# A width-31 convolution regrouped to 16 time phases x 8 channels, with Silu behind the relayout, channel sums on four column strips and gates computed as columns

## The chip, the cores and the metric

The kernel runs on the eight cores of one Trainium2 chip. Each core takes 2048 of the 16384 rows, with 32 rows ahead of them for the convolutions, and no core waits for another. The metric is the device time of the slowest core, in microseconds (us). A core has TensorE (PE in the profile, with its weight loads as PEld), VectorE (DVE), ScalarE (ACT), GpSimd (POOL) and SyncE (SP); SyncE and GpSimd issue the transfers, which 16 DMA engines carry out.

## What is computed

One block with two sub-layers. The change lies in mixer A of the first: a gated linear unit, a causal depthwise convolution over 31 steps, a LayerNorm over the channels, Silu, and a product. It also touches how the two gates (1 + gate) come about.

```python
mod = silu(c) @ w_ada + b_ada                  # one row of 6 x 1024
shift1, scale1, gate1, shift2, scale2, gate2 = split(mod, 6)
h = layernorm(x) * (1 + scale1) + shift1       # (16384, 1024)
a_val, a_gate, b_gb, b_gc, b_x, g_a, g_b = split(h @ w_in + b_in)
u = a_val * sigmoid(a_gate)                    # "GLU" below
u = causal_depthwise_conv31(u, conv_a_w) + conv_a_b
u = silu(layernorm(u, ln_a_g, ln_a_b))         # "u2" below
y_a = u @ w_a_out + b_a_out
y_b = (b_gb * causal_depthwise_conv3(b_gc * b_x, conv_b_w)) @ w_b_out   # "xc" is b_gc * b_x, "Gb" is b_gb
m = sigmoid(g_a) * y_a + sigmoid(g_b) * y_b    # "merge"
x = layernorm(ALPHA * x + (1 + gate1) * (m @ w_o + b_o), ln1_g, ln1_b)
# then layernorm, up (4096), relu squared, down, (1 + gate2), layernorm
```

## The kernel before

A core works on two blocks of 1024 rows, one after the other. Each goes through these stages: GLU, "xc" with the convolution, Gb, and merge; the up and down products of both blocks come last. Every engine does its instructions in the order of the program, and waits at each for the events that it needs. All products go through one helper (line 161); transfers go through `Eng.dma` (L113) or `dma_group` (L138).

*Layout.* Activations lie with channels on partitions and time along the row. Time is stored by phase: phase r holds the rows r, r + R, ..., with R = 8, so a block is 8 phases of 128 columns, each with 4 columns more in front for the rows before it (132 in all).

*GLU.* `pair` (L777 to L813) makes two products of eight steps each, an activation on ScalarE (tile `sg`) and, on VectorE, the multiplication that writes `u` (L808); in block 0 a small instruction masks the first columns (L775). A block has 24 pairs: 8 channel tiles by three cuts of the phases (3, 3 and 2 phases, list `CH`). Banks come from a rotation of six.

*Relayout and convolution.* After every second channel tile, SyncE issues one transfer per phase that moves 16 channels of 8 positions into the tile `ur` so that a partition there is a phase and a channel: 8 phases x 16 channels. The convolution is then a product with a 128 x 128 weight tile `wt` for each of 64 channel groups and each of 5 lags. VectorE makes the weight tiles (L869) from a table `wtab` (128 x 2560), which GpSimd loads as the last of the first weight transfers, and a mask. `conv_chunk` (L872 to L892) takes four groups: 20 products of 128 columns, then VectorE adds the bias into `cbuf`. In the xc stage, one chunk stands behind each of the first 16 of 24 pairs. ScalarE makes a copy and the square of each chunk (`cbf`, `csq`), and `flush_stats` (L858) adds them over partitions with two products of 512 columns on the full array, in banks 6 and 7.

*LayerNorm and Silu.* `norm_step` (L937) follows behind the pairs 17 to 23 of xc and behind the pairs of Gb: VectorE subtracts the mean and multiplies (L921), ScalarE does Silu in pieces of 128 columns into `nb` (L929, two buffers), and SyncE moves a finished group back to channels on partitions (`u2`; the profile calls it `u`), 8 transfers a group.

*Gb.* Sixteen pairs (L986 to L1024): eight products, an evacuation to `sg` by ScalarE (L999) or VectorE (L1002), three to five products with diagonal tiles `dg` for the short convolution, and a multiplication on VectorE that writes `v`.

*Gates.* `ada_gate` (L468) makes a whole 128 x 512 tile with equal rows, from a row of biases (`arow`, product with a row of ones) and eight products of 512 columns, for each half of a gate; once in the middle of GLU of block 0 (pair 18) and once in Gb of block 0. Other columns of `mod` are made with one-column products (`ada_cols`). In Gb of block 1, GpSimd multiplies the two halves of `w_o` by the gate (`scale_wo`, L1242), each in one instruction.

## Time and profile before

| | us |
|---|---|
| median of three runs (range) | 1223.59 (1221.96 to 1226.87) |
| profiled execution, span on its slowest core (core 3) | 1222.9 |
| spans of the eight cores in it | 1211.4 to 1222.9 |
| GLU of block 0, about | 54 to 122 |
| xc with the convolution, block 0 | 122 to 208 |
| Gb, block 0 | 208 to 264 |
| merge, block 0 | 264 to 377 |
| GLU, xc, Gb of block 1 | 377 to 432, to 514, to 582 |
| merge of block 1, then up and down of both | 582 to 1223 |

TensorE is busy for 1122.9 us, 92% of the span, VectorE for 673.1, ScalarE for 428.5 and GpSimd for 178.2. A row of a timeline gives the start, the time that the instruction or run of like instructions took, engine, line, operation, what it writes and reads, the shapes, the count, and in square brackets how long the engine had stood before it and what ended that. A row of a queue's share gives packets, megabytes and the time that the packets took as a share of the 16 engines. "idle before" of a wait for several events is put down to the last.

### The profile page before, as it was taken

Reading aid. Unit: us, or ns where it says so; the run is one execution under the profiler, and the core shown is the slowest. Engines: PE = TensorE matmul, PEld = TensorE weight load, DVE = VectorE, ACT = ScalarE, POOL = GpSimd, SP = SyncE. Lnnn points to the kernel's source line nnn. Section 1 sums busy time; section 2 is a strip of 40 time slices with the busy share of each in tenths; the row PEclk is TensorE's granted clock in tenths of the full one; section 3 lists DMA queues with packets and bytes.
Section 4 is the critical chain, followed back from the end, with each engine's and each line's share of the span. In section 5 each row is a group of like instructions: output and inputs, shape, how many; then the busy total and the mean of one; then the engine's idle time right before and its main releaser. Section 6 shows DMA issues by size and latency. Waiting matters only on the chain.

```text
span 1222.9 us, 19036 instructions; the slowest of 8 cores (1211.4 to 1222.9 us)
## 1 busy us (share of the span) xinstructions
PE 1122.9 (92%) x6512; PEld 582.9 (48%) x6512; DVE 673.1 (55%) x1114; ACT 428.5 (35%) x755; POOL 178.2 (15%) x143
## 2 busy tenths in 40 slices
PE   1399999799999999965999999999999989999994
PEld 1266776344445677522444444444444434444441
DVE  6243775746653266567578767777115842220557
ACT  3231335634442234553356653545200033430000
POOL 3000011021100000124212112020060010002300
PEclk9999999899999999987999999999999999999998
DMA  9999776996545653493557575554945299455412
GB/s 214 144 170 160 112 107 87 200 194 104 70 69 90 107 84 50 55 176 51 117 119 142 104 162 98 124 101 90 251 67 94 87 191 205 73 86 82 71 52 86
DMA packets 151782, 141.93 MB, mean 116 GB/s; under 512 B 37860, under 2 KB 140516, under 8 KB 151432
## 3 DMA queue, kind: packets, MB, share of 16 engines
q0 software_dynamic: 104144, 86.65, 50.3%
q1 hardware_dynamic: 47544, 54.07, 15.8%
q8 instruction: 54, 0.88, 0.3%
q14 instruction: 40, 0.33, 0.1%
HBM read 202.04 MB, written 16.78 MB: 179 GB/s over the span
## 4 chain that ended last, share of the span: by engine, by line
PE 74%; DVE 11%; DMA 6%; issue 4%; ACT 2%; SPq 1%; DVEq 0%; POOL 0%; ACTq 0%; another core or an unknown queue 0%; POOLq 0%
PE bank L161 73%; DMA wada<-w_ada 4%; DMA u<-nb 2%; DVE slot L484 2%; DVE cbuf L921 2%; DVE x1r L499 2%; DVE x1r L1120 1%; DVE gt L1118 1%; SPq L138 1%; DMA y<-x1r 1%; PE bank L515 1%; ACT nb L929 1%; DVE fT L1100 1%; DVE x L499 1%; DVE x L501 1%
## 5 line engine op out<-in xcount | busy, mean ns | idle before, releaser
L161 PE MATMUL bank<-hT,wb 128*128 128x512 bf16 (+4 forms) x2304 | 421.7, 337 | 36.8 <-ACT sg L999 15.5
L161 PEld LDWEIGHTS bank<-hT,wb 128*128 128x128 bf16 x2304 | 224.1, 98 | 209.3 <-issue 52.1
L161 PE MATMUL bank<-h2T,wb 128*128 128x512 bf16 x1024 | 226.3, 381 | 5.6 <-ACT rr L1098 2.1
L161 PE MATMUL bank<-wb,fT 128*128 128x512 bf16 x1024 | 221.3, 379 | 1.3 <-ACT rr L1098 1.3
L161 PEld LDWEIGHTS bank<-h2T,wb 128*128 128x128 bf16 x1024 | 99.9, 98 | 126.8 <-issue 9.6
L161 PEld LDWEIGHTS bank<-wb,fT 128*128 128x128 bf16 x1024 | 100.2, 98 | 122.3 <-issue 1.8
L1100 DVE TENSOR_TENSOR fT<-rr 128x512 bf16<-128x512 bf16 x128 | 63.9, 514 | 99.2 <-ACT rr L1098 99.1
L1098 ACT ACTIVATE rr<-bank,pvec 128x512 bf16<-128x512 f32 x128 | 84.2, 683 | 96.0 <-PE bank L161 85.7
L489 ACT ACTIVATE slot<-slot,eps 128x1 f32<-128x1 f32 (+1 forms) x65 | 17.9, 291 | 273.0 <-DVE slot L486 257.0
L138 POOL DMA_DIRECT2D wb<-w_in x38 | 34.0, 902 | 364.5 <-PE bank L161 343.7
L801 ACT ACTIVATE sg<-bank,pvec 128x396 f32<-128x396 f32 (+3 forms) x96 | 51.5, 541 | 85.7 <-PE bank L161 76.0
L1118 DVE TENSOR_TENSOR gt<-bank,g2b 128x512 f32<-128x512 f32 x32 | 21.8, 680 | 107.8 <-PE bank L161 107.8
L929 ACT ACTIVATE nb<-cbuf,pvec 128x128 bf16<-128x128 f32 x128 | 62.7, 491 | 40.0 <-DMA u<-nb 15.5
L1045 ACT ACTIVATE sg<-bank,pvec 128x512 f32<-128x512 f32 x64 | 43.5, 683 | 79.7 <-PE bank L161 78.1
L808 DVE SCALAR_TENSOR_TENSOR u<-bank,pvec,sg 128x396 bf16<-128x396 f32 (+3 forms) x48 | 27.8, 579 | 78.1 <-PE bank L161 70.7
L161 PE MATMUL bank<-v,wb 128*128 128x512 bf16 x256 | 60.4, 379 | 0.0
L161 PE MATMUL bank<-u,wb 128*128 128x512 bf16 x256 | 60.4, 379 | 0.0
L161 PE MATMUL bank<-wo,merged 128*128 128x512 bf16 x256 | 57.9, 379 | 0.0
L808 DVE SCALAR_TENSOR_TENSOR p<-bank,pvec,sg 128x396 bf16<-128x396 f32 (+3 forms) x48 | 27.7, 578 | 45.4 <-PE bank L161 27.4
L484 DVE BATCH_NORM_STATS2 slot<-x 128x6 f32<-128x512 f32 x64 | 44.4, 694 | 6.6
L1058 DVE SCALAR_TENSOR_TENSOR tb<-bank,pvec,sg 128x512 f32<-128x512 f32 x32 | 24.0, 751 | 43.6 <-PE bank L161 26.8
L138 POOL DMA_DIRECT2D wb<-w_up x16 | 14.2, 890 | 229.0 <-PE bank L161 185.5
(102 smaller groups left out, 1101.1 us busy)
## 6 DMA issues: line engine op xcount, KB each, us to landing
wb<-w_in POOLq DMA_DIRECT2D x18, 1024.0 KB, 15.7
wb<-w_up POOLq DMA_DIRECT2D x16, 1024.0 KB, 13.4
wb<-w_down POOLq DMA_DIRECT2D x16, 1024.0 KB, 8.3
wada<-w_ada POOLq DMA_DIRECT2D x12, 1024.0 KB, 22.1
wb<-w_in POOLq DMA_DIRECT2D x20, 512.0 KB, 9.5
xt<-xs SPq DMA_DIRECT2D x16, 512.0 KB, 11.9
x<-xs SPq DMA_DIRECT2D x16, 512.0 KB, 6.2
x1d<-x SPq DMA_DIRECT2D x16, 512.0 KB, 4.2
```

What stands on the lines that cost most here:

```text
L138: inst = eng.h.dma_start(out=out, in_=in_)
L161: inst = pe.h.matmul(out, lhsT, rhs, start=self.first, stop=last)
L484: dve.op(lambda e: e.bn_stats(st[:npart, hh, :], src[:npart, hh * 512:(hh + 1) * 512]), reads=[rsrc, res], writes=[res])
L499: dve.op(lambda e: e.scalar_tensor_tensor(dst, dst, sl["mv"][:npart, 0:1], g_b, ALU.subtract, ALU.mult), reads=[rdst, sl["res"], r_bc], wr ...
L801: act.op(lambda e: e.activation(sg[k][:, 0:n], bank_ap[bi][:, 0:n], func, bias=pvec[:, PV_BIN + ca + j:PV_BIN + ca + 1 + j], scale=1.0), r ...
L808: dve.op(lambda e: e.scalar_tensor_tensor(cols(dst, j), view(bank_ap[bi2]), pvec[:, PV_BIN + cb + j:PV_BIN + cb + 1 + j], view(sg[k]), ALU ...
L921: dve.op(lambda e: e.tensor_tensor(v_, v_, src_.unsqueeze(1).broadcast_to([128, 8, NPH]), op_), reads=rr_ + [r_lna], writes=rr_)
L929: act.op(lambda e: e.activation(nb[:, s_, :], cbuf[:, jb, s_, :], AF.Silu, bias=pvec[:, PV_LAB + gi:PV_LAB + gi + 1], scale=pvec[:, PV_LAG ...
L1045: act.op(lambda e: e.activation(sg[k], bank_ap[bi], AF.Sigmoid, bias=pvec[:, bcol:bcol + 1], scale=1.0), reads=[bank_res[bi], r_pvec], wri ...
L1098: act.op(lambda e: e.activation(rr[k], bank_ap[bi], AF.Relu, bias=pvec[:, PV_BUP + fc:PV_BUP + fc + 1], scale=1.0), reads=[bank_res[bi], r ...
L1100: dve.op(lambda e: e.tensor_tensor(fT[:, fc, s * 512:(s + 1) * 512], rr[k], rr[k], ALU.mult), reads=[r_rr[k]], writes=[r_fT[fc][s]])
L1118: dve.op(lambda e: e.tensor_tensor(gt[t % 2], bank_ap[t], g2b[:, hs], ALU.mult), reads=[bank_res[t], r_g2], writes=[r_gt[t % 2]])
```

## The change

R becomes 16 and a group 8 channels: a block is then 16 phases of 64 columns (66 with those in front), and a partition of `ur` is one of 16 phases and 8 channels. There are 128 groups of 3 lags, so a chunk (16 of them now) has 24 products of 64 columns, and each weight table row is longer (6144 columns). What follows from it:

- The relayouts take one transfer per phase, so 16 where there were 8. Each has 8 partitions on its phase side.
- The x rows of a tile are two phases, so loads of x and stores of y are two transfers of 64 partitions each. The copy of x in memory between the sub-layers is contiguous.
- Block 1 cuts its phases into two instead of three, so its GLU and xc have 16 pairs.
- The first seven weight tiles are made inside GLU, behind every second pair from pair 10 in block 0 (2 in block 1), in the memory that `cbuf` takes later. The chunks stand behind the first 13 pairs of xc in block 0 (one or two each) and the first 8 in block 1.
- `flush_stats` puts the four products of two chunks on four strips of 32 columns of the array, all in bank 6. VectorE reduces the bank, and two products with a constant `smat` add up the strips.
- `norm_step` writes `nb` (three buffers) on VectorE. Silu comes behind the relayout, in place on `u2`, at eight of the Gb pairs, with 1024 columns at a time. All `sg` of Gb go to ScalarE.
- The gates are 64 one-column products each; VectorE adds the bias and scales. SyncE stores the 1024 values (`gd`) and loads them back to all partitions.
- `scale_wo` becomes eight instructions, one behind each of the last eight Gb pairs of block 1. `bc`, a tile of LayerNorm rows, lies on the memory of `wtab` and is loaded in Gb of block 1.

```diff
-R = 8
+R = 16
 NPH = TB // R
-GC = 16
+GC = 8
-LAGS = 5
-CH = [(0, 3), (3, 6), (6, 8)]
+LAGS = 3
+NQ = 16
+GPQ = NG // NQ
+CHS = [[(0, 3), (3, 6), (6, 8)], [(0, 4), (4, 8)]]
+PRE = 7
...
+    def ada_spread(bi, k_, gb, rgb):
+        gt_ = modT[:, 32 + 8 * k_:40 + 8 * k_]
+        rt_, rd_ = Res("gT%d" % k_), Res("gd%d" % k_)
+        dve.op(lambda e: e.scalar_tensor_tensor(gt_, bank_ap[bi][:, 0:8], 1.0, pvec[:, PV_BADA + 32 + 8 * k_:PV_BADA + 40 + 8 * k_], ALU.add, ALU.add),
+               reads=[bank_res[bi], r_pvec], writes=[rt_])
+        dve.op(lambda e: e.tensor_scalar(gt_, gt_, 1.0 / ALPHA, None, ALU.mult), reads=[rt_], writes=[rt_])
+        with nc.allow_non_contiguous_dma(reason="1024 gate values"):
+            sp.dma(gd[k_].rearrange("(k p) -> p k", p=128), gt_, own("gd%d" % k_), reads=[rt_], writes=[rd_])
+        sp.dma(gb, gd[k_:k_ + 1, :].broadcast_to([128, D]), own("gb%d" % k_), reads=[rd_], writes=[rgb])
...
-                        dma_group(sp, [(ur[GC * r:GC * (r + 1), jb], u[:, 2 * jb:2 * jb + 2, r * PW:(r + 1) * PW]) for r in range(*CH[c])],
+                        dma_group(sp, [(ur[GC * r:GC * (r + 1), jb], u[:, 2 * jb:2 * jb + 2, r * PW:(r + 1) * PW]) for r in range(*span(c))],
                                   own("ur%d_%d" % (jb, c)), reads=[r_u[2 * jb][c], r_u[2 * jb + 1][c]], writes=[r_ur[jb][c]])
                     glu_side(n_)
+                    if n_ >= first_build and (n_ - first_build) % 2 == 0:
+                        build_wt((n_ - first_build) // 2)
...
+        def flush_stats():
+            for _ in range(2):
                 q_ = pend.pop(0)
-                t_ = q_ % 3
-                sgrp1.mm(bank_ap[6], smask, cbf[t_], [r_cmask, r_cbf[t_]], last=(q_ == 15), mark=[r_cbf[t_]])
-                sgrp2.mm(bank_ap[7], smask, csq[t_], [r_cmask, r_csq[t_]], last=(q_ == 15), mark=[r_csq[t_]])
+                for i_, (t_, rt_) in enumerate(((cbf[q_ % 4], r_cbf[q_ % 4]), (csq[q_ % 4], r_csq[q_ % 4]))):
+                    k_ = (q_ % 2) * 2 + i_
+                    sgrps[k_].mm(bank_ap[6][32 * k_:32 * k_ + 32, :], smask, t_, [r_cmask, rt_], last=(q_ >= NQ - 2), mark=[rt_])
...
+            nb, rn = L["nb"][jb % 3], L["r_nb"][jb % 3]
+            dve.op(lambda e: e.tensor_tensor(nb[:, hh * 16:(hh + 1) * 16, :], v_, rstd.unsqueeze(1).broadcast_to([128, 16, NPH]), ALU.mult),
+                   reads=rr_ + [r_lna], writes=[rn[hh]])
+            if hh == 1:
+                dma_group(sp, [(L["u2"][:, 2 * jb:2 * jb + 2, q * NPH:(q + 1) * NPH], nb[q:128:R]) for q in range(R)],
+                          own("u2_%d" % jb), reads=rn, writes=[L["r_u2"][jb]])
+
+        def silu(j):
+            act.op(lambda e: e.activation(L["u2"][:, j, :], L["u2"][:, j, :], AF.Silu,
+                                          bias=pvec[:, PV_LAB + j:PV_LAB + j + 1], scale=pvec[:, PV_LAG + j:PV_LAG + j + 1]),
+                   reads=[L["r_u2"][j // 2], r_pvec], writes=[L["r_u2"][j // 2]])
...
+                    while cq < NQ and cq * last_conv < NQ * (n_ + 1):
+                        conv_chunk(cq)
+                        cq += 1
```

Three places show where instructions stand now. A row of the order names line, operation, tiles, shape, and in brackets the events that the engine waits for; `d..` are landings of transfers, and a number at the end of a tile's name is one of its buffers.

On VectorE at the end of GLU in block 0, before the change, the first weight tile stands behind the last `u`:

```order
L808 SCALAR_TENSOR_TENSOR u_563<-bank,pvec_43,sg_566 128x264 [waits s_pe,s_act]
L775 TENSOR_SCALAR u_563<-u_563,pvec_43 128x2x4 [waits s_dve]
L808 SCALAR_TENSOR_TENSOR u_563<-bank,pvec_43,sg_567 128x264 [waits s_pe,s_act]
L775 TENSOR_SCALAR u_563<-u_563,pvec_43 128x2x4 [waits s_dve]
L816 COPY halo_80<-u_563 128x256 [waits s_dve]
L869 TENSOR_TENSOR wt_1356<-wtab_44,cmask_45 128x2560 [waits d28_wtab]
```

After it, in the middle of GLU, behind the `u` of pair 10:

```order
L817 SCALAR_TENSOR_TENSOR u_560<-bank,pvec_43,sg_563 128x264 [waits s_pe,s_act]
L784 TENSOR_SCALAR u_560<-u_560,pvec_43 128x4x2 [waits s_dve]
L841 TENSOR_TENSOR wt_925<-wtab_44,cmask_46 128x3072 [waits d25_wtab,d4_ada0]
L817 SCALAR_TENSOR_TENSOR u_560<-bank,pvec_43,sg_564 128x264 [waits s_pe,s_act]
L784 TENSOR_SCALAR u_560<-u_560,pvec_43 128x4x2 [waits s_dve]
L817 SCALAR_TENSOR_TENSOR u_560<-bank,pvec_43,sg_562 128x396 [waits s_pe,s_act]
```

The wait for the table moved ahead of the `u` of pair 11 and of all that follow.

On SyncE's queue at the end of GLU and the start of the relayout back, before the change:

```order
L138 DMA ur_564<-u_563 16x16x132
L138 DMA ur_564<-u_563 16x16x132 [waits s_dve]
L138 DMA ur_564<-u_563 16x16x132
L138 DMA u_93_2476<-nb_2477 128x2x128 [waits s_act,d29_ur0_0,s_pe,d31_ur0_1,d33_ur0_2]
L138 DMA u_93_2476<-nb_2477 128x2x128 x7
```

After it:

```order
L144 DMA ur_561<-u_560 8x32x66 [waits s_dve]
L144 DMA ur_561<-u_560 8x32x66 x5
L119 DMA gd<-modT_57 128x8x1 [waits s_dve]
L119 DMA g1b_55<-gd 128x1024 [waits d35_gd0]
L144 DMA ur_561<-u_560 8x32x66 [waits s_dve]
L144 DMA ur_561<-u_560 8x32x66 x5
L144 DMA ur_561<-u_560 8x32x66 [waits s_dve]
L144 DMA ur_561<-u_560 8x32x66 x3
L144 DMA ur_561<-u_560 8x32x66 [waits s_dve]
L144 DMA ur_561<-u_560 8x32x66 x3
L144 DMA u_105_2557<-nb_2558 128x2x64 [waits s_dve,d26_ur0_0,s_pe,d28_ur0_1,d30_ur0_2]
L144 DMA u_105_2557<-nb_2558 128x2x64 x15
```

The gate's store and load (`gd`, `g1b`) now stand between the 50th and the 51st of the 64 `ur` transfers, and a group's way back has 16 transfers.

On VectorE where xc of block 0 ends and Gb begins, before the change:

```order
L921 TENSOR_TENSOR cbuf_1355<-cbuf_1355,mean_1364 128x1024
L816 COPY halo_81<-p_1367 128x256 [waits s_dve]
L1016 TENSOR_TENSOR v_2780<-bank,sg_565 128x512 [waits s_pe,s_act,d29_ur0_0,d31_ur0_1]
L921 TENSOR_TENSOR cbuf_1355<-cbuf_1355,rstd_1365 128x1024 [waits s_dve]
L1002 TENSOR_SCALAR sg_566<-bank,pvec_43 128x512 [waits s_pe]
```

After it:

```order
L941 TENSOR_TENSOR cbuf_1448<-cbuf_1448,lna_1458 128x1024
L945 TENSOR_TENSOR nb_2558<-cbuf_1448,lna_1459 128x1024 [waits s_dve,d40_u2_0]
L825 COPY halo_80<-p_1461 128x256
L1027 TENSOR_TENSOR v_2947<-bank,sg_562 128x512 [waits s_pe,s_act,d26_ur0_0,d28_ur0_1]
L941 TENSOR_TENSOR cbuf_1448<-cbuf_1448,lna_1458 128x1024
```

The normalization now writes `nb` on VectorE, and waits there, ahead of the first `v`, until the first group's way back has landed.

## Rows read from the trace of the kernel before

**Rows 1.** the page: the chain that ended last, by engine.

```profile
PE 74%; DVE 11%; DMA 6%; issue 4%; ACT 2%; SPq 1%; DVEq 0%; POOL 0%; ACTq 0%; another core or an unknown queue 0%; POOLq 0%
```

**Rows 2.** timeline of TensorE in GLU, xc: start us, us, instructions, [idle before].

```profile
106.38 1.12 PE L161 MATMUL bank<-arow,onesf 1*128 1x512 f32 x2
...
112.05 12.72 PE L161 MATMUL bank<-hT,wb 128*128 128x396 bf16 x96
125.40 1.28 PE L161 MATMUL bank<-ur,wt 128*128 128x128 bf16 x20 [0.62 <-DVE wt L869]
126.52 1.67 PE L161 MATMUL bank<-hT,wb 128*128 128x396 bf16 x9
...
189.49 0.38 PE L161 MATMUL bank<-cbf,cmask 128*128 128x512 bf16 x1
...
190.36 7.32 PE L161 MATMUL bank<-hT,wb 128*128 128x264 bf16 x48
197.52 1.74 PE L161 MATMUL bank<-cact,wada 128*128 128x1 bf16 x64
199.12 9.12 PE L161 MATMUL bank<-hT,wb 128*128 128x264 bf16 x64
```

**Rows 3.** timeline of VectorE in GLU of block 0: pair 10's u.

```profile
86.06 0.49 DVE L808 SCALAR_TENSOR_TENSOR u<-bank,pvec,sg 128x264 bf16<-128x264 f32 x1 [0.97 <-PE bank L161]
```

**Rows 4.** the tile wtab: builders, issue, and us from issue to landing.

```profile
L869 DVE TENSOR_TENSOR wt<-wtab,cmask x32: 1480/1483/1487, 123.3 to 486.8; 128x2560 bf16<-128x2560 bf16 x32
L113 POOL DMA_DIRECT2D wtab<-wtab x1: 572/572/572, 12.8 to 12.8; - x1
...
DMA to landing us min/median/max: 85.7/85.7/85.7
```

**Rows 5.** DMA queues in 64:116 (one row), 123:131 (two), 252:255 (one).

```profile
q0 software_dynamic: 6451, 7.00, 89.1%
...
q0 software_dynamic: 1213, 1.23, 91.4%
q1 hardware_dynamic: 1213, 0.30, 29.8%
...
q1 hardware_dynamic: 1564, 0.38, 61.1%
```

**Rows 6.** the page: DMA packets by size, and two kinds of issues.

```profile
DMA packets 151782, 141.93 MB, mean 116 GB/s; under 512 B 37860, under 2 KB 140516, under 8 KB 151432
...
ur<-u SPq DMA_DIRECT2D x64, 66.0 KB, 8.6
...
arow<-rows SPq DMA_DIRECT2D x4, 2.0 KB
```

**Rows 7.** timeline of SyncE: the relayout transfers of u in block 0.

```profile
68.89 55.53 SPq L138 DMA_DIRECT2D ur<-u  x32
```

**Rows 8.** timeline of GpSimd: weight transfers issued late in xc of block 0.

```profile
199.49 1.75 POOL L138 DMA_DIRECT2D wada<-w_ada  x2 [28.71 <-PE bank L161]
```

**Rows 9.** timeline of TensorE in Gb of block 0.

```profile
232.83 3.57 PE L161 MATMUL bank<-hT,wb 128*128 128x512 bf16 x8 [6.29 <-ACT sg L999]
...
240.25 1.89 PE L161 MATMUL bank<-hT,wb 128*128 128x512 bf16 x8
...
245.00 1.89 PE L161 MATMUL bank<-hT,wb 128*128 128x512 bf16 x8
```

**Rows 10.** stretch 230:235: busy of PE, PEld, DVE, ACT, POOL; PEclk; DMA.

```profile
230.00:235.00 5.00, 2.17 (x6) 0.81 (x7) 2.07 (x3) 4.42 (x10) 0.00 (x0) 0.64 1.36 184
```

**Rows 11.** timelines of TensorE, GpSimd and VectorE in Gb of block 1.

```profile
540.94 3.57 PE L161 MATMUL bank<-hT,wb 128*128 128x512 bf16 x8 [8.86 <-ACT sg L999]
...
563.75 2.72 PE L161 MATMUL bank<-hT,wb 128*128 128x512 bf16 x6 [13.31 <-DVE sg L1002]
...
545.94 15.91 POOL L1244 TENSOR_TENSOR wo<-wo,g1b 128x4096 bf16<-128x4096 bf16 x2
...
546.50 16.45 DVE L921 TENSOR_TENSOR cbuf<-cbuf,rstd 128x1024 f32<-128x1024 f32 x1
```

375 lines of the change are left out of this document (183 added, 192 removed).

## The prediction, made before the result was known

> **What bounds the kernel now.** I read the page first, for its share of busy time: the span is 1222.9 us and the chain that ended last is three quarters TensorE [rows 1]. So work taken from TensorE counts where it has no wait, and any new wait adds to it. The reader is to see in the timeline of TensorE which stretches the change touches [rows 2], then in those of VectorE, ScalarE, GpSimd and SyncE who it will have to wait for: the weight table [rows 3, 4], the relayout transfers [rows 5 to 8], and the two places where it already stands, in the Gb stage of each block [rows 9 to 11]. The sum is made against the profiled 1222.9; the median of the runs, 1223.6, lies 0.7 above.
>
> **What TensorE gives up.**
> - *Convolution.* A chunk of 20 products on 128 columns takes 126.52 - 125.40 = 1.12 us, 56 ns each [rows 2]. Now it has 24 products on 64 columns. No 64-column product of this kind is in the trace; the ends are the 128-column price, 56 ns, and the one-column price, (199.12 - 197.52)/64 = 25 ns [rows 2]. Half of 56 is 28, little above the lower end; I take 29, since time seems to go with columns. A chunk is then 0.70 us, 0.42 less, over 32 chunks **-13.6**. The ends give -16.6 and +7.2.
> - *Sums.* Four products in a flush take 190.36 - 189.49 = 0.87 us [rows 2]; 16 flushes in all. Now the four go to four 32-column strips of the array. If they ran side by side a flush would be one product, 0.22 us (-10.4); if one after the other, nothing is won, and a switch of the array's shape could cost something (+2). No row shows strips; I take half, **-6.7**. Behind them, VectorE reduces the strips and TensorE does two small products on the result before it goes on: this is a new round trip, with the next pair of products queued behind it on TensorE. By a VectorE operation of about half a microsecond [rows 3] and a hand-over each way I take 1.2 per block, **+2.4** (1.4 to 4).
> - *Gates.* The products with row vectors fill 112.05 - 106.38 = 5.67 us, twice. 64 one-column products take 1.6 [rows 2]. **-8.1**. The two small VectorE steps lie beside them; the store and the broadcast load that follow on SyncE come below.
> - *Silu* behind the relayout, 16 wide operations for 128 small ones, frees ScalarE, which is on the path only in Gb; its price is in the waits there. Block 1's wider pairs (same columns), the split row transfers and the contiguous x1 stores I cost at nothing: the columns are the same, and the rows are fetched long ahead under products. Without that cover they cost a microsecond or two.
>
> Together -26.0.
>
> **The weight table.** The builds of convolution weights move from the end of GLU into it; the first stands on VectorE right behind the eleventh u operation, which starts at 86.06 [rows 3]. The table was issued at 12.8 and landed 85.7 later, at 98.5 [rows 4]; before, nobody needed it until 123. It grows from 2560 to 6144 columns, 0.92 MB more, still last in the first row of weight transfers. The weight queue moves 1.23 MB in 8 us there [rows 5], so 0.92 MB is 6 us at that pace; larger rows go somewhat faster, I take 5, landing at 103.5. VectorE then stands from 87 to 103.5, and the build takes 1483 ns x 3072/2560 = 1.8 us: 105.3. Behind it wait all u operations, and these free the banks. TensorE has six banks, two to a pair: it goes on for three pairs of 2.4 to 2.7 us, to 94.4, and stands until about 105.8: 11.4. After a stand it runs slower for a while: the two pairs from 232.83 to 240.25 took 7.42, the next two, to 245.00, 4.75 [rows 9], and the granted clock of that stretch is 0.64 [rows 10], partly its lower level, 1.2 of 2.4 GHz. So 2.7 more, called the slow clock below. **+14.1** (0, if the build came to stand behind a landed table, to 18).
>
> **The relayout of u.** It doubles: 64 transfers a block for 32, each of 256 pieces still (66 KB were 264 bytes a piece; now 132). The question is how many engines share a transfer. 64 + 64 relayout transfers of 256 pieces are 32768 of the 37860 packets under 512 bytes; 5092 remain. The page's list has 322 issues; 318 x 16 + 4 x 1 = 5092: one small closing packet for each engine that took part, sixteen for all but the four one-partition rows "arow", which had one [rows 6]. So a side of 16 partitions gets 16 engines, of one partition one. The new side has 8: **I take 8 engines**, by the same proportion, which is between these two rows; 16 is the other end. Then an engine has 32 pieces of each transfer. Against weights the two queues take turns, 1213 to 1213 packets in 8 us, so 8 x 16/1213 = 105 ns a piece; with no weights 3 x 16 x 0.611/1564 = 19 ns [rows 5]. A transfer is 3.4 us against weights, 0.6 alone.
>
> The Trainium skill (DMA: Bandwidth & Descriptors, section "Why a DMA increments its semaphore by 16 and not by 1") says that the count of engines is the largest number up to 16 that divides the slowest dimension of both sides. By it eight partitions give eight; the arow packets agree with it at one partition, and no run here shows eight. By it the time is the forecast below; without it, with sixteen engines, it is the first rival.
>
> The first group of channels is whole after the 28th transfer: 28 x 32 = 896 pieces on an engine. They start at 68.9 [rows 7]. Weights keep their queue 89% busy from 64 to 116 [rows 5], and those asked for behind the stand go on to about 146. By 105 ns an engine passes about 130 pieces to 85; then, estimated, 120 under the table's longer rows, 130 to 117, 75 in a gap, 170 to 132, 135 to 146: 760 in all. The last 136 go alone, in 2.6 us: about 150. The convolution's first chunks are wanted behind the first xc pair: the run of products to 124.8 [rows 2] ends with that pair, so 124.8 - 4.1 for the gates + 14.1 = 134.8. TensorE stands about 15.5, and the slow clock adds 2.7: **+18.2**. Behind them stand xc's own products, which do not need ur at all. The ends are 0, were the 28th in time, and 30, were every piece to go at 105 ns (163).
>
> The later half: the gate store (4-byte pieces) and the broadcast load that waits for it stand on SyncE's queue in front of the last 14 u transfers. The store lands only behind the 50 transfers before it, 150 + 22 x 0.6 = 163, then come its own 1024 pieces, the load, and ten issues: the 60th at 174 to 179. Chunk 8 wants it after seven pairs and eight chunks, at about 173. **+6** with the slow clock (0 to 12).
>
> **Gb.** In block 0 TensorE now stands 6.29, behind ScalarE, which waits there for the relayout; with 2.7 for the clock, 9.0 [rows 9]. The new relayout has 16 transfers per group. VectorE must wait for the first group's landing (the fourth group uses its buffer) before the halo copy and the first v of Gb. These start some 15 us before Gb; weights come in from 9 us before [rows 8]; ten transfers remain, at 2.2 to 3.4 us (2.2 an estimate between 0.6 and 3.4, since the weights come in smaller packets there), so they land about 19 us into Gb. TensorE has three pairs, 8 us: it stands 11 to 12, 2.7 for the clock, and some for Silu's later groups: 18 lost. **+9**. In block 1, 8.86 and 13.31 were lost, and about 4 by the clock [rows 11]: 26.4. There GpSimd's two multiplications held VectorE for 16.45 instead of 1.2; in eight pieces of 2 us, at later pairs, that goes. But behind it the relayout is next: 16 transfers at 2.2 are 35 us from 10 before Gb, so 17 stood, clock and Silu 6: 23 lost. **-3.4**.
>
> Sum: -26.0 + 14.1 + 18.2 + 6 + 9 - 3.4 = +17.9, so 1222.9 + 17.9 = 1241.
>
> **Rivals.**
> - *Sixteen engines (faster).* Then a transfer has 16 pieces per engine, 1.7 us: the 28th lands by 117, before it is wanted; chunk 8 still waits for the gate store, 8 with the clock; Gb of block 0 stays, block 1 loses 5 instead of 26. -26.0 + 14.1 + 8 - 21 = -25: **1198**. For it: today's shape does get sixteen. Against: the arow packets. It decides from about 12 engines.
> - *The first wait pays for the later ones (no change).* While TensorE stands for u, weights land and none are asked for, so that the late half and Gb of block 0 find a free queue: without 6 and 9, **1226**. For it: the weights of the next stage are asked for only when products release the last ones. Against: the weights before Gb are asked for at 199.5, late in xc [rows 8].
> - *Columns do not set a product's price.* At 56 ns per 64 columns the convolution costs 7.2 more instead of 13.6 less: **1262**. For it: weights of 128 x 128 are loaded for every product. Against: one-column products at 25 ns load the same.
>
> The Trainium skill (TensorEngine Tiling (Array Packing), "Key Properties") says that a change of the tiling mode drains the engine. For the strips that speaks for the upper end of that term, 1241 + 8.7 = 1250; no row here shows strips.
>
> **How the numbers follow.** The forecast has 0.48, sixteen engines 0.22, the paid wait 0.18, the product price 0.12. Half a per cent, 6 us, is about what a measurement can tell. Faster: the first rival and a part of the second, 0.26. Same: most of the second and an edge, 0.15. Slower: the rest, 0.59. The range reaches from below the first rival, 1195, to just over the third, 1266. The likeliest case by itself holds 1228 to 1256, from its u wait and the Gb terms.
>
> **What would show it.** Eight engines: packets under 512 bytes near 73,500 rather than 75,600 (128 + 128 transfers with 8 or 16 closing packets), and u landings of over 15 us. VectorE's first build would end a wait for the table near 103; the first chunk's wait would name ur and last over 10 us; chunk starts to ends would be 0.70. If the waits name nothing on those places, the forecast is wrong towards 1200; if a chunk takes over 1.1 us, towards 1264.

## The result: slower by 4%, and the profile after

The changed kernel takes 1274.85 us (median). Against the kernel before on the same chip that is 1.041 times the time (95% interval 1.038 to 1.043), some 50 us more. It is slower, as forecast, but by three times the 17 us forecast, and 1274.85 lies outside the stated range, 1195 to 1266. The profiled execution took 1276.0, its slowest core 1275.0. In some executions the cores of one die show a lower granted clock for a while and take longer; the times that follow are of the others (the kernel after: 1273.7), and stretches with it are not compared.

The page of the kernel after: the span, the DMA packets, and the chain that ended last, by engine. Rows 1 and 6 are the same lines of before.

```profile
span 1275.0 us, 18764 instructions; the slowest of 8 cores (1262.3 to 1275.0 us)
...
DMA packets 187852, 143.94 MB, mean 113 GB/s; under 512 B 73552, under 2 KB 176336, under 8 KB 187376
...
PE 58%; SPq 16%; DVE 11%; DMA 6%; issue 6%; ACT 2%; another core or an unknown queue 1%; DVEq 0%; POOL 0%; ACTq 0%; POOLq 0%
```

TensorE's share of the chain falls from 74% [rows 1] to 58%, and SyncE's queue, 1% before, has 16%: the chain now runs through the transfers that SyncE issues. Of the waits of the kernel after (engine, line, what it waited for: us in total, times, longest), these concern the relayout and the table:

```profile
ACT u L952 <- DMA u<-nb: 51.0, 6, 14.8
...
PE bank L167 <- DMA ur<-u: 40.7, 2, 28.6
...
DVE nb L945 <- DMA u<-nb: 30.8, 2, 22.0
...
DVE wt L841 <- DMA wtab<-wtab: 15.2, 1, 15.2
```

The first and third of these are the relayout back (nb to u), the second the relayout to the convolution (u to ur), the last the weight table. To place them I read three marks from each core's TensorE timeline in each block: the first convolution chunk, the first dg product and the first product on v. Mean stretches over the eight cores, in us:

| | GLU, block 0 | xc, block 0 | Gb, block 0 | merge of block 0, GLU of block 1 | xc, block 1 | Gb, block 1 | rest | mean span |
|---|---|---|---|---|---|---|---|---|
| before | 125.7 | 84.9 | 52.6 | 170.7 | 80.7 | 63.7 | 638.4 | 1216.7 |
| after | 149.5 | 106.0 | 65.6 | 171.0 | 70.3 | 67.6 | 639.2 | 1269.1 |
| measured | +23.8 | +21.1 | +13.0 | +0.3 | -10.4 | +3.9 | +0.8 | +52.5 |
| forecast | +28.2 | -3.0 | +4.9 | 0 | -9.0 | -3.4 | 0 | +17.7 |

The forecast's row puts its terms into these stretches: chunks and sums half to each block, a gate to GLU and one to Gb of block 0, the later half to xc. Of the 35 us between the two last rows 24 lie in xc of block 0, 8 and 7 in the two Gb stages. Each core's times count from its own first instruction.

TensorE of the kernel after, GLU and xc of block 0 (start us, us, instructions, [idle before <- releaser]):

```profile
103.98 14.72 PE L167 MATMUL bank<-hT,wb 128*128 128x396 bf16 x72 [9.97 <-DVE u L817]
118.53 1.74 PE L167 MATMUL bank<-cact,wada 128*128 128x1 bf16 x64
120.14 12.72 PE L167 MATMUL bank<-hT,wb 128*128 128x396 bf16 x96
...
144.92 2.72 PE L167 MATMUL bank<-ur,wt 128*128 128x64 bf16 x48 [12.06 <-DMA ur<-u]
...
151.40 0.88 PE L167 MATMUL bank<-ur,wt 128*128 128x64 bf16 x24
152.12 1.96 PE L167 MATMUL bank<-hT,wb 128*128 128x264 bf16 x16
...
197.79 1.44 PE L167 MATMUL bank<-ur,wt 128*128 128x64 bf16 x24 [28.63 <-DMA ur<-u]
...
227.91 0.63 PE L167 MATMUL bank<-lna,smat 128*128 128x64 f32 x4 [1.68 <-DVE lna L919]
```

Three stands are there: 9.97 for the table (VectorE's u, held behind the first build), 12.06 for the first channel group, 28.63 in the middle of xc. Between them the work itself is as cheap as meant: a chunk takes 152.12 - 151.40 = 0.72 us, the gate products 1.6.

SyncE of the kernel after, same stretch. This shows what stands in its queue at the 28.63:

```profile
161.24 0.54 SPq L119 DMA_DIRECT2D gd<-modT  x1
172.18 0.33 SPq L119 DMA_DIRECT2D g1b<-gd  x1
172.60 23.87 SPq L144 DMA_DIRECT2D ur<-u  x14
```

The gate store, 1024 values of 4 bytes, was issued at 161.24. The load that spreads the gate over 128 partitions waits for it until 172.18. Behind that load stand the last 14 transfers that the convolution needs, and they take until 196.47.

### The profile page after: what moved, and what is told of

Same layout as the page of the kernel before. It is cut to its first block, busy times and chain, and to the rows that moved or that the text cites. A ratio compares the mean times of both kernels' runs of the same rounds, so it can differ in the third digit from the quotient of the medians.

```text
span 1275.0 us, 18764 instructions; the slowest of 8 cores (1262.3 to 1275.0 us)
## 1 busy us (share of the span) xinstructions
PE 1104.3 (87%) x6480; PEld 546.4 (43%) x6480; DVE 649.6 (51%) x1084; ACT 390.9 (31%) x637; POOL 178.8 (14%) x149
## 2 busy tenths in 40 slices
DMA packets 187852, 143.94 MB, mean 113 GB/s; under 512 B 73552, under 2 KB 176336, under 8 KB 187376
## 4 chain that ended last, share of the span: by engine, by line
PE 58%; SPq 16%; DVE 11%; DMA 6%; issue 6%; ACT 2%; another core or an unknown queue 1%; DVEq 0%; POOL 0%; ACTq 0%; POOLq 0%
PE bank L167 58%; SPq L144 16%; DMA wada<-w_ada 3%; DVE slot L481 2%; DVE x1r L496 2%; DVE x1r L1133 1%; DVE gt L1131 1%; DMA gd<-modT 1%; DVE fT L1113 1%; PE bank L512 1%; DMA y<-x1r 1%; DVE x L498 1%; DVE x L496 1%; DVE p L817 0%
## 5 line engine op out<-in xcount | busy, mean ns | idle before, releaser
L167 PE MATMUL bank<-hT,wb 128*128 128x512 bf16 (+2 forms) x2048 | 428.6, 365 | 37.6 <-ACT sg L1014 21.7
L167 PEld LDWEIGHTS bank<-hT,wb 128*128 128x128 bf16 x2048 | 202.3, 100 | 232.2 <-issue 60.4
L167 PEld LDWEIGHTS bank<-wb,fT 128*128 128x128 bf16 x1024 | 100.2, 98 | 120.8
L1111 ACT ACTIVATE rr<-bank,pvec 128x512 bf16<-128x512 f32 x128 | 84.1, 683 | 93.1 <-PE bank L167 83.8
L810 ACT ACTIVATE sg<-bank,pvec 128x396 f32<-128x396 f32 (+2 forms) x80 | 47.9, 602 | 129.1 <-PE bank L167 100.2
L167 PE MATMUL bank<-ur,wt 128*128 128x64 bf16 x768 | 29.1, 197 | 41.7 <-DMA ur<-u 40.7
L841 DVE TENSOR_TENSOR wt<-wtab,cmask 128x3072 bf16<-128x3072 bf16 x32 | 56.0, 1750 | 15.2 <-DMA wtab<-wtab 15.2
L1027 DVE TENSOR_TENSOR v<-bank,sg 128x512 bf16<-128x512 f32 x32 | 21.5, 688 | 67.1 <-ACT sg L1014 67.0
L817 DVE SCALAR_TENSOR_TENSOR u<-bank,pvec,sg 128x396 bf16<-128x396 f32 (+2 forms) x40 | 26.0, 650 | 55.5 <-PE bank L167 49.4
L167 PE MATMUL bank<-p,dg 128*128 128x512 bf16 (+4 forms) x128 | 28.7, 349 | 25.1 <-DVE v L1027 25.1
```

The source lines that it names most:

```text
L167: inst = pe.h.matmul(out, lhsT, rhs, start=self.first, stop=last)
L810: act.op(lambda e: e.activation(sg[k][:, 0:n], bank_ap[bi][:, 0:n], func, bias=pvec[:, PV_BIN + ca + j:PV_BIN + ca + 1 + j], scale=1.0), r ...
L817: dve.op(lambda e: e.scalar_tensor_tensor(cols(dst, j), view(bank_ap[bi2]), pvec[:, PV_BIN + cb + j:PV_BIN + cb + 1 + j], view(sg[k]), ALU ...
L841: dve.op(lambda e: e.tensor_tensor(t.rearrange("p a m (c q) -> p (a m) c q", q=R), tab, msk, ALU.mult), reads=[r_wtab, r_cmask], writes=[rt])
L1027: dve.op(lambda e: e.tensor_tensor(v[:, j, s * 512:(s + 1) * 512], bank_ap[bi2], sg[k], ALU.mult), reads=[bank_res[bi2], r_sg[k]], writes= ...
L1111: act.op(lambda e: e.activation(rr[k], bank_ap[bi], AF.Relu, bias=pvec[:, PV_BUP + fc:PV_BUP + fc + 1], scale=1.0), reads=[bank_res[bi], r ...
```

## Experiments

In the edits below `...` stands for what is left out.

### What makes the long stand in xc

**The gate out of the queue.** The store and the load go behind the last u transfer; the arithmetic of the gate stays where it was.

```diff
+            if k_ == 0:
+                side["gate"] = (gt_, rt_, rd_)
+                return
...
+        elif n == 23:
+            gate_out()          # the gd store and the g1b load
```

> The changed kernel with the gate's store and broadcast load issued behind the last of the 64 u transfers instead of between the 50th and the 51st. If the gate's place in SyncE's queue makes the second wait on u (28.6 us), that wait falls to under 8 us and the time to about 1250 us (1245 to 1257). If eight engines are simply too few for the u transfers, the second wait stays above 20 us and the time above 1268 us.

Measured: 1261.3 us, 1.032 times before (1.027 to 1.036), 12 under the kernel after; the wait falls as expected, the time stays above the 1245 to 1257 that were expected with it. xc of block 0 takes 92.0 on the mean core, 14 less; no other stretch moves by over 1.5. TensorE of this kernel:

```profile
149.63 2.72 PE L167 MATMUL bank<-ur,wt 128*128 128x64 bf16 x48 [14.59 <-DMA ur<-u]
...
175.41 0.87 PE L167 MATMUL bank<-ur,wt 128*128 128x64 bf16 x24 [2.66 <-DMA ur<-u]
...
188.14 0.72 PE L167 MATMUL bank<-cact,wada 128*128 128x1 bf16 x23 [1.00 <-issue]
...
193.40 0.50 PE L167 MATMUL bank<-cact,wada 128*128 128x1 bf16 x13 [2.50 <-issue]
```

So most of the stand was the queue order: of 12 to 29 us over the cores, 2.66 is left here, and at most 8.3 on any core. Beside it stand pauses of TensorE that wait for nothing the profile shows ("issue"), some 6 us in sum between 184 and 196, while the store, issued at 175.63, was under way until 195.34. On core 0 one of them is 6.16 us long. The kernel after has such pauses too, of up to 2.4 us, on six of its cores. The first wait is as long as before: it has nothing to do with the gate.

**The store left out.** As before, but the load takes its rows from a table.

```diff
-            sp.dma(gd[0].rearrange("(k p) -> p k", p=128), gt_, ...)
-        sp.dma(g1b, gd[0:1, :].broadcast_to([128, D]), ...)
+        sp.dma(g1b, bc_d[:, 0:1024], ...)
```

> The changed kernel (16 phases), the gate's load moved behind the last u transfer, and its store left out (the load reads a table of LayerNorm rows, so it computes with a wrong gate). Against the kernel with both moved (1263 us, xc of block 0 92 us on average, 5 to 8 us of pauses of TensorE in it): if the store of single values is the rest, xc of block 0 takes 80 to 85 us and the time is 1250 to 1256. If the rest is the relayout itself, xc stays at 89 or more and the time at 1260 or more.

Measured: 1254.6 us, 1.027 (1.023 to 1.030), 7 under the run before it. The two intervals overlap, so the stretch has to decide: xc of block 0 takes 83.7 on the mean of cores 0 to 3, where the late store has 92.2 and the kernel after 103.2, and no core has one of the pauses. The store, then, costs another 8.5 us in xc even where no transfer stands behind it but the gate's own load. The load takes a few us here, on core 0:

```profile
L119 SPq DMA_DIRECT2D g1b<-bc x1: 2101/2101/2101, 171.2 to 171.2; - x1
...
DMA to landing us min/median/max: 5.7/5.7/5.7
```

On the other seven it is 3.7 to 4.2.

**The gate by products.** Neither store nor load: two products with a scaled identity spread the gate, as a high and a low bf16 part.

```diff
-            sp.dma(gd[k_]..., gt_, ...)
-        sp.dma(gb, gd[k_:k_ + 1, :].broadcast_to([128, D]), ...)
+        for h in range(2):
+            dve.op(... gw[:, 0] = ident * gh[:, 4 * h:4 * h + 4] ...)
+            dve.op(... gw[:, 1] = ident * gt_[:, 4 * h:4 * h + 4] ...)
+            for i_ in range(2):
+                g_.mm(bank_ap[b2], ones_b, gw[:, i_]...)
+            dve.op(... gb[:, h * 512:(h + 1) * 512] = bank ...)
```

> The changed kernel (16 phases) with the gate spread over partitions by four products of 512 columns with the identity scaled by the gate (two bf16 parts), so that its store and load are gone from SyncE's queue. If those two transfers make the second wait on u, it goes: time 1245 to 1256 us. If the place in the queue was all, and not the transfers, it does no better than the kernel with the gate's transfers behind the last u transfer, 1263 us.

Measured: 1263.3 us, 1.033 (1.031 to 1.035): no better than the late store. The wait in the middle of xc is 4 to 10 us on cores 0 to 3, for 16 to 19 in the kernel after. My version paid in another place: on core 0 TensorE waits for VectorE's scaled identities 2.68 and 2.44 us at the first gate, 4.56 and 2.44 at the second, 12 in all. It agrees with the queue as the larger part of the stand, and says nothing finer.

**A load from 128 distinct rows.** Is the load slow because all 128 partitions read the one row?

```diff
-        sp.dma(gb, gd[k_:k_ + 1, :].broadcast_to([128, D]), ...)
+        sp.dma(gb, bc_d[:, 0:1024], ...)
```

> The changed kernel, whose load of the gate to 128 partitions reads 128 different rows of another table in memory (so it computes with a wrong gate). It tells why that load took 18.8 us on core 7 and 3 us on core 3. If 128 reads of one 4 KB row are slow, it lands within 5 us on every core. If it is the other cores' stores of single values that hold it up, it still takes over 10 us on the cores that come first, and all cores end together.

This was one execution, 1309.6 us; only the load is read from it. In the kernel after the same load takes 18.8 us on core 7, where it is issued early (172.2), and 5.1, not 3, on core 3, where it is issued last:

```profile
187.77 0.33 SPq L119 DMA_DIRECT2D g1b<-gd  x1
...
DMA to landing us min/median/max: 5.1/5.1/5.1
```

On all cores it ends between 189 and 193, whenever it began (171.3 to 187.8). With distinct rows the pattern is the same: 12.7 and 11.9 us on the early cores 2 and 7, some 4.2 on the late ones. So the single row is not the cause. That the loads end together, after the last core's store, fits a load held up by other cores' stores, and the run without the store bears it out: there the load reads distinct rows as here, is issued at 171.2 to 176.1, and takes 3.7 to 5.7 us on every core, the early ones too. How much the other cores' stores do and how much a rest of the core's own is not separated.

### The first wait

**Builds late.** The first seven builds of block 0 go behind the last pairs of GLU, long after the table has landed.

```diff
-        first_build = 8 * NC - 2 * PRE
+        first_build, bstep = (8 * NC - PRE, 1) if b == 0 else (8 * NC - 2 * PRE, 2)
```

> The changed kernel with the first seven weight tiles of block 0 built behind pairs 17 to 23 of GLU instead of 10, 12, ... 22, when the table has landed. Either way VectorE's 15 us wait for the table goes. If that wait costs its full price, the time falls by 12.7 us to about 1262. If the u transfers are late anyway, the first wait on u grows by what is saved (from 12 to about 22 us) and the time stays within 5 us of 1275; I expect this one.

Measured: 1279.1 us, 1.044 (1.041 to 1.047): no gain. The stand for the table, 10.0 on the mean core, is gone, and TensorE of this kernel stands longer at the next place, 29.2 on the mean core for 16.4. On the slowest core:

```profile
151.85 2.72 PE L167 MATMUL bank<-ur,wt 128*128 128x64 bf16 x48 [30.05 <-DMA ur<-u]
```

The transfers of u set when the convolution begins, 150.2 us on the mean core against 149.5, and the table only decides where TensorE stands until then.

### The regrouping by itself

**All else, with 8 phases of 16 channels.** Silu behind the relayout, sums on four strips, gates as columns, GpSimd's eight pieces; the tiles as in the kernel before.

```diff
-R = 16
+R = 8
-GC = 8
+GC = 16
-LAGS = 3
+LAGS = 5
```

(and the sizes that follow from them)

> The changed kernel at 8 phases x 16 channels and 5 lags, as before the change, with all its other parts kept (Silu behind the relayout, strips, gates as columns and their place in the queue, early builds, the split multiplication of w_o). If the 8-channel groups make the waits: no first wait on u, a second one of about 10 us, Gb about 10 us shorter in each block; with 13 us of convolution products back, about 1240 us (1228 to 1250). If the other parts make them, above 1262 us.

Measured: 1202.3 us, 0.982 times before (0.980 to 0.984), 71 under the kernel after and below the expected 1228 to 1250: Gb falls by over twice the 10 us a block that were expected. The mean stretches of this and later kernels:

| | GLU, block 0 | xc, block 0 | Gb, block 0 | merge, GLU | xc, block 1 | Gb, block 1 | rest |
|---|---|---|---|---|---|---|---|
| after (16 phases) | 149.5 | 106.0 | 65.6 | 171.0 | 70.3 | 67.6 | 639.2 |
| all else, 8 phases | 126.6 | 99.1 | 40.4 | 171.0 | 76.5 | 44.5 | 637.2 |
| the same, gate and builds late | 120.8 | 84.1 | 41.8 | 171.0 | 76.5 | 44.3 | 637.3 |
| before, pieces of 8 partitions | 124.8 | 84.9 | 61.0 | 170.7 | 80.7 | 72.4 | 639.0 |
| before, pieces of 16 partitions | 125.2 | 84.9 | 54.7 | 170.7 | 80.7 | 67.0 | 639.4 |

The regrouping does save what the forecast gave it, 76.5 - 70.3 = 6.2 us in xc of block 1 (forecast: 6.8 a block), and it costs 23 in GLU, 7 in xc, 25 and 23 in the two Gb. The whole loss is there. The smaller weight table comes with the 8 phases; its share of the 23 in GLU was not run by itself.

**The same with the gate and the builds late.** Both edits above, on 8 phases.

```diff
+        elif n == 23:
+            gate_out()
-        first_build = 8 * NC - 2 * PRE
+        first_build, bstep = (8 * NC - PRE, 1) if b == 0 else (8 * NC - 2 * PRE, 2)
```

> As the kernel at 8 phases x 16 channels with the other parts of the change, but with the gate's store and load behind the last u transfer, and block 0's first weight tiles built behind pairs 17 to 23 of GLU. If the waits on u, on the table and on GpSimd's long multiplications are all there is against the change, none is left, and the gains of the sums (8), the gates (8) and Gb of block 1 (13 or more) show: 1190 to 1205 us. If the place of Silu behind the relayout costs something by itself in Gb, 1210 to 1225 us.

Measured: 1186.5 us, 0.968 (0.965 to 0.972), below the expected 1190 to 1205. This kernel beats the one before by 37 us and the one after by 87. On 8 phases the late builds come with a gain (GLU 5.8 less): there no wait for u takes the place of the table's.

**Eight engines alone, in the kernel before.** Each relayout transfer is cut in two, once into halves of 8 partitions, once (control) by channel tile, which leaves 16 partitions. Both have the same pieces and the same number of transfers; the relayout back is cut in the same two ways.

```diff
-  [(ur[GC * r:GC * (r + 1), jb], u[:, 2 * jb:2 * jb + 2, ...]) for r ...]
+  [(ur[GC * r + 8 * h_:GC * r + 8 * h_ + 8, jb], u[64 * h_:64 * h_ + 64, 2 * jb:2 * jb + 2, ...]) for r ... for h_ in range(2)]
control:
+  [(ur[GC * r:GC * (r + 1), jb, :, h_], u[:, 2 * jb + h_, ...]) for r ... for h_ in range(2)]
```

> The kernel before, each relayout transfer cut into two of 8 partitions on the phase side (as many pieces, of the same 264 and 256 bytes, in twice as many transfers). If a side of 8 partitions means 8 engines, packets under 512 bytes stay at 37,860 (twice the transfers, half the closing packets each), each engine has twice the pieces, and the kernel is slower by 15 us or more, most of it in the Gb stages, in waits for the relayout. If all 16 engines share such a transfer, there are 39,908 of these packets and it costs no more than the cut by columns does.

> The control: the kernel before, each relayout transfer cut into two by its two channel tiles, with all 16 partitions in each: as many transfers as in the cut to 8 partitions, as many pieces, on 16 engines. 39,908 packets under 512 bytes. If the number of engines matters, the time stays within 6 us of the kernel before; if the number of transfers and SyncE's time to issue them does, it is as slow as the cut to 8 partitions.

Measured: 1242.3 us, 1.015 (1.011 to 1.019), for 8 partitions; 1226.2, 1.002 (1.001 to 1.004), for 16. The pages, 8 partitions first, then 16:

```profile
DMA packets 151783, 141.94 MB, mean 114 GB/s; under 512 B 37860, under 2 KB 140516, under 8 KB 151432
```

```profile
DMA packets 153831, 141.95 MB, mean 116 GB/s; under 512 B 39908, under 2 KB 142564, under 8 KB 153480
```

The control has 39908 - 37860 = 2048 more small packets: 256 transfers with 16 closing packets each instead of 8. So a side of 8 partitions gets eight engines. The Trainium skill (DMA: Bandwidth & Descriptors, "Why a DMA increments its semaphore by 16 and not by 1") gives the count as the largest number up to 16 that divides the slowest dimension of both sides, and these packets agree with it.

The price is 1242.3 - 1226.2 = 16 us on the slowest core, 11 on the mean one, and the table shows it in the two Gb alone. TensorE, Gb of block 0, again 8 partitions first:

```profile
242.51 3.57 PE L161 MATMUL bank<-hT,wb 128*128 128x512 bf16 x8 [15.01 <-ACT sg L999]
```

```profile
234.91 3.57 PE L161 MATMUL bank<-hT,wb 128*128 128x512 bf16 x8 [7.91 <-ACT sg L999]
```

In the kernel before this stand was 6.29 [rows 9].

### GpSimd's multiplication

**The eight pieces, in the kernel before.**

```diff
-        elif n in (11, 14):
-            scale_wo(n // 14)
+        elif n >= 8:
+            scale_wo((n - 8) // 4, (n - 8) % 4)
```

> The kernel before with one part of the change alone: w_o multiplied in eight pieces, one behind each of the last eight Gb pairs of block 1, instead of two long instructions. If each piece gives VectorE its turn, the 13.3 us stand there goes and the time is 1208 to 1213 us. If the pieces run back to back and hold VectorE's normalization as the long ones did, within 5 us of 1224.

Measured: 1212.2 us, 0.989 (0.986 to 0.993); Gb of block 1 falls from 63.7 to 54.0. GpSimd, then VectorE of this kernel:

```profile
548.22 20.93 POOL L1244 TENSOR_TENSOR wo<-wo,g1b 128x1024 bf16<-128x1024 bf16 x8
```

```profile
548.77 2.69 DVE L921 TENSOR_TENSOR cbuf<-cbuf,rstd 128x1024 f32<-128x1024 f32 x1
```

VectorE's normalization, which took 16.45 us beside the long instructions [rows 11], slips in between the short ones.

**Two long instructions on 8 phases.** The opposite: the best kernel so far with the undivided multiplication.

```diff
-        elif n >= 8:
-            scale_wo((n - 8) // 4, (n - 8) % 4)
+        elif n in (11, 14):
+            scale_wo(n // 14, 0)
```

> The 8-phase kernel with the other parts of the change, gate transfers late and builds late (1186 us), with w_o multiplied by the gate in two long GpSimd instructions again, behind Gb pairs 11 and 14 of block 1. If the split is what shortens Gb of block 1 by 19 us, it takes 1197 to 1203 us. If the long instructions only hold VectorE's operations with two operands in SBUF, and of those only one or two small builds are left at that point since the normalization is done by then, it stays within 4 us of 1186. I expect the second.

Measured: 1182.3 us, 0.967 (0.961 to 0.972): the pieces are worth nothing here. VectorE's last normalization, then GpSimd:

```profile
503.55 1.22 DVE L954 TENSOR_TENSOR nb<-cbuf,lna 128x1024 bf16<-128x1024 f32 x1
```

```profile
517.35 8.00 POOL L1268 TENSOR_TENSOR wo<-wo,g1b 128x4096 bf16<-128x4096 bf16 x1 [2.14 <-DMA wo<-w_o]
```

The normalization ends over 12 us before GpSimd starts, so there is little left to hold up. The same edit is worth some 13 us in the kernel before (1.1% of 1224) and nothing here.

### What the store costs

**No store, on 8 phases.** As the run of 16 phases without it.

```diff
-            sp.dma(gd[0].rearrange("(k p) -> p k", p=128), gt_, ...)
```

> The same 8-phase kernel (1186 us) without the store of 1024 single gate values in GLU of block 0: the load that follows reads a table of LayerNorm rows, so that it computes with a wrong gate. In the kernel with the store, two weight loads of 1 MB issued at its time took 32 us to land and TensorE paused 2.2 us at 148 with nothing in the profile to wait for. If the store slows every queue while it drains, these loads land in 15 to 20 us and the pause is gone; if they are slow for another reason, both stay.

One execution: 1177.1 us. DMA queues in the 6 us from 136 to 142 (packets, MB, share of 16 engines' time): with the store, gate and builds late, and then without it.

```profile
q0 software_dynamic: 250, 0.24, 74.5%
...
q1 hardware_dynamic: 251, 0.00, 5.6%
```

```profile
q0 software_dynamic: 891, 0.90, 105.6%
...
q1 hardware_dynamic: 34, 0.10, 6.9%
```

In the same 6 us 250 weight packets pass beside 251 pieces of the store, one for one, and 891 without it. The two weight loads issued there land after 32.0 us with it and after 23.2 without (means of the two; 15 to 20 were expected), and the pauses of TensorE are gone on every core, in the kernel with the store this one:

```profile
148.39 2.27 PE L167 MATMUL bank<-ur,wt 128*128 128x128 bf16 x20 [2.17 <-issue]
```

**The gate as rows of 512 bytes.** A product with the identity turns the gate into 8 rows of 128 values, stored as 8 pieces in place of 1024; in two kernels that differ in where the small tile lies.

```diff
+            for i_ in range(2):
+                g_.mm(bank_ap[b2][0:8, 0:128], gh[:, i_, :], ident, ...)
+            dve.op(... gr = bank[0:8, 0:128] ...)
-            sp.dma(gd[0].rearrange("(k p) -> p k", p=128), gt_, ...)
+            sp.dma(gd[k_].rearrange("(k p) -> k p", p=128), gr, ...)
```

> The best so far (8 phases, gate transfers and first builds late, w_o multiplied in two instructions, 1182 us), with the gate turned into 8 rows of 128 by two small products with the identity, so that it is stored as 8 pieces of 512 bytes instead of 1024 of 4. If the single values are what holds up the weight loads and TensorE's pauses, xc of block 0 takes 82 to 83 us instead of 85 and the kernel 1175 to 1181 us; if any store and load there does, 1182 us as without it.

> The 8-phase kernel at its best (1182 us) with the gate stored as 8 pieces of 512 bytes, and its small tiles in memory that nobody waits for. If single values make the store slow, the store lands in under 10 us, the pauses are gone, xc of block 0 takes 82 to 84 us instead of 85 and the time is 1175 to 1181 us. If any store there costs the same, 1182 us.

The first put the tile in memory that ScalarE writes, which brought a wait of TensorE (4.64 us on the slowest core), and took 1185.7 and 1188.9 us; its total decides nothing. The second took 1182.8 us, 0.967 (0.964 to 0.970). On core 0 of it, SyncE issues the store and then the load that waits for it:

```profile
123.32 0.68 SPq L119 DMA_DIRECT2D gd<-grow  x1
132.67 0.35 SPq L119 DMA_DIRECT2D g1b<-gd  x1
```

So the store has landed after 9.4 us at most; over the cores it is 8.8 to 15.0, under the expected 10 on two of them, where the 4-byte store of the kernel with two long instructions takes 29.6 to 34.7. The pauses are gone, and xc of block 0 takes 82.7, as without a store. Yet the time is that of the kernel with two long instructions and the 4-byte store, 1182.3, and the expected 1175 to 1181 is missed: on 8 phases the 1.4 to 2.6 us that xc gains do not reach the end.

## Why the prediction went wrong, step by step

**What TensorE gives up: right.** Chunks take 0.72 (0.70 forecast). Block 1, where nothing waits in xc, shows the sum of chunks and sums clean: -10.4 for -9.0. A chunk with a flush behind it takes 158.45 - 157.31 = 1.14 us to the next pair's first product, so the flush costs 1.14 - 0.72 = 0.42, where 0.43 was taken; 0.33 of it lie behind its first product. The lna round trip is a wait of 1.68 where 1.2 was taken. One flush of the kernel after, on TensorE:

```profile
157.31 0.88 PE L167 MATMUL bank<-ur,wt 128*128 128x64 bf16 x24
158.12 0.39 PE L167 MATMUL bank<-cbf,cmask 128*32 128x512 bf16 x1
...
158.45 2.85 PE L167 MATMUL bank<-hT,wb 128*128 128x396 bf16 x16
```

The third rival, columns not setting the price, is refuted by the 0.72. The Trainium skill (TensorEngine Tiling (Array Packing), "Key Properties") has a drain at a change of the tiling mode; here four strip products and both changes together cost 0.42 us, against 0.87 for the four full products [rows 2]. One full product is 0.87/4 = 0.22, so the two changes cost 0.2 us together at most, by this estimate.

**The weight table: right.** It landed at 101.5 (issued at 12.5, 89.0 later; forecast 103.5), VectorE waited 15.2 (16.5), TensorE 9.97 (11.4):

```profile
L119 POOL DMA_DIRECT2D wtab<-wtab x1: 652/652/652, 12.5 to 12.5; - x1
...
DMA to landing us min/median/max: 89.0/89.0/89.0
```

The two waits were summed rightly too, the second counted from the end of the first. What I did not draw from that sum, and the run with late builds shows: the low end that I gave to this term, 0, would have lowered nothing, since the wait for u takes over what the table gives back.

**Eight engines: right.** 73552 small packets (73,500 forecast, 75,600 for sixteen), and the run with halves of 8 partitions shows eight engines in the kernel before. The turns against weights hold on the eight engines. DMA queues of the kernel after, from 130 to 140:

```profile
q0 software_dynamic: 1486, 1.51, 104.0%
...
q1 hardware_dynamic: 727, 0.09, 12.1%
```

1486/16 = 93 weight packets, if they spread evenly, and 727/8 = 91 pieces on an engine: one for one, 110 ns a piece (105 forecast). The first wait, 9 to 20 us over the cores, 16.4 on the mean one and 12.06 on the slowest, was forecast at 15.5. The rival of sixteen engines falls, and so does that of the paid wait: the later waits grew.

**The later half: the step that failed.** "The 60th at 174 to 179", +6, at most 12. The 50 transfers before the gate went out as forecast (the store was issued at 161.24; 163 was the forecast landing). But the store took 10.9 us and the load 18.8 on that core, 29.7 together, where I had allowed 11 to 16 for both and the ten issues behind them; on the others they took 25 to 29. No row of before has a store of 4-byte values with a needed transfer behind it, and I priced the 1024 pieces like pieces of the relayout. The bound should have gone to a whole stand in xc: everything behind the load on SyncE's queue waits for a store to memory and a load from it, whose price no row gave. In place of +6 the stand is 28.63 us on the slowest core. On cores 0 to 3, xc goes from 103.2 to 92.2 as the store and the load move, and to 83.7 as the store is dropped: 19.5 us back, of 21.3 over the forecast (84.9 - 3.0 = 81.9).

**Gb of block 0: mis-sized.** The stretch is +13.0 for +4.9. VectorE of the kernel after, at the buffer that the fourth group needs, and TensorE behind it:

```profile
281.28 1.23 DVE L945 TENSOR_TENSOR nb<-cbuf,lna 128x1024 bf16<-128x1024 f32 x1 [22.01 <-DMA u<-nb]
```

```profile
283.44 1.44 PE L167 MATMUL bank<-p,dg 128*128 128x512 bf16 x3 [19.49 <-DVE v L1027]
```

The wait and its place were forecast, but 11 to 12 us of it, so that 8 are missing here. The first group's 16 transfers took from 243.94, the first issue on SyncE, to 281: 37 us, 2.3 each. That is the price that I had taken for the last ten (2.2); I had the first six pass at the price without weights beside them, and they did not. The first issue came 12.7 us before Gb, where I had taken 15, and the weights were asked for 2.4 us behind it (246.33), where I had taken 6: from 243 to 247, before weight packets run, 700 small packets pass, 2.7 transfers.

**Gb of block 1: mis-sized.** The stretch is +3.9 for -3.4. GpSimd no longer holds VectorE, as forecast, and the relayout is next, as forecast. But it stands there several times: each later group's Silu waits on ScalarE for its landing, and the sg that TensorE needs stands behind it. ScalarE, then TensorE, of the kernel after:

```profile
602.96 1.24 ACT L952 ACTIVATE u<-u,pvec 128x1024 bf16<-128x1024 bf16 x1 [14.79 <-DMA u<-nb]
...
614.80 1.24 ACT L952 ACTIVATE u<-u,pvec 128x1024 bf16<-128x1024 bf16 x1 [7.74 <-DMA u<-nb]
...
629.71 1.24 ACT L952 ACTIVATE u<-u,pvec 128x1024 bf16<-128x1024 bf16 x1 [10.82 <-DMA u<-nb]
```

```profile
580.79 1.44 PE L167 MATMUL bank<-p,dg 128*128 128x512 bf16 x3 [5.56 <-DVE v L1027]
...
604.92 3.57 PE L167 MATMUL bank<-hT,wb 128*128 128x512 bf16 x8 [10.08 <-ACT sg L1014]
...
631.67 3.39 PE L167 MATMUL bank<-hT,wb 128*128 128x512 bf16 x8 [7.61 <-ACT sg L1014]
```

I had counted one stand of 17 for the first group and 6 for clock and Silu together. The stands alone add to 5.56 + 10.08 + 7.61 = 23.3, and behind the two longer ones the next eight products take 3.57 and 3.39 us, for 1.89 in the pairs of [rows 9] that run at full clock. With 16 partitions on a side (8 phases) this stretch is 44.5 instead of 67.6, so the regrouping is the cause. How the 23 divide between eight engines, twice the transfers and twice the pieces stays open: in the kernel before the engines alone cost 5.4 us on the mean core here (72.4 - 67.0) and 6.3 in block 0, twice the transfers with the same pieces 3.3 (67.0 - 63.7) and 2.1. What Silu behind the relayout is worth by itself was not run; on 8 phases Gb of block 0 falls by 12, of which the forecast gave the gate 4.

## What to carry to other kernels

Before a relayout gets more phases, count the partitions on its narrower side: with 8 for 16 it had half the engines here, each piece waited its turn against the weights, and with twice the transfers and pieces what the products saved (6 us a block) was lost several times over. A small store and a load that depends on it do not belong in a queue in front of transfers that the next stage needs, however few bytes they have. When a wait is removed, look for the one right behind it: the table's wait cost nothing extra ahead of the one for u, and GpSimd's pieces were worth 13 us in one kernel and none in another.

## What the runs showed of the hardware

- A store of 1024 scattered 4-byte values is dear for everyone: 10.9 to 21.7 us to land in the kernel after (the four cores that show it), 30.9 to 34.6 beside weights in the 8-phase kernel with the gate late, where 250 weight packets passed in 6 us instead of 891. With the same values as eight rows of 512 bytes the load behind it could go after 8.8 to 15.0 us.
- During that store TensorE paused for up to 6.2 us at a time with nothing to wait for that the profile shows; without the store, or with the eight rows, no core had such a pause. What it waited for is not shown.
- Beside such stores the one-row load takes 5.1 us on a core that starts late and 18.8 on one that starts early, and ends on all cores within 4 us. With no store under way on any core a load of as many bytes takes 3.7 to 5.7 on every core.
- A relayout transfer with 8 partitions on one side runs on eight engines, by its closing packets; with the same pieces and as many transfers that cost 16 us of 1226.
- Four products on four column strips of 32, with both changes of the array's shape, cost TensorE 0.42 us, where four on the full array take 0.87.
